# Dot products that read one operand from PSUM in place of SBUF, in a decoder step with expert lookups

**Profile.** How to read it: one execution, slowest core, us unless ns; L and a number is a source line. 1 busy time by engine, 2 the same in 40 slices (tenths; PEclk the granted TensorE clock), 3 DMA queues, 4 the chain that set the end, 5 groups by cost and what they waited for, 6 DMA issues and landing times. The chain is left out here.

```text
span 4612.5 us, 41301 instructions
## 1 busy us (share of the span) xinstructions
PE 3304.8 (72%) x11510; PEld 1835.1 (40%) x11510; DVE 2879.6 (62%) x5807; ACT 852.5 (18%) x2007; POOL 2617.6 (57%) x2244
## 2 busy tenths in 40 slices
PE   6945868847397789565787966787888424667776
PEld 2523553325154554352455425444554211222421
DVE  1236355638857639787774687876638887774353
ACT  1123110011242122113221221142112101011110
POOL 0026300037777657687775666767646687666574
PEclk8965978868599899787998988889999756789896
DMA  5524345469899989899998889999979899999995
GB/s 209 175 86 138 115 128 177 162 180 365 326 333 346 345 318 346 329 394 341 369 374 323 306 315 380 365 352 333 361 274 328 282 326 367 385 402 393 329 364 158
DMA packets 557822, 1372.35 MB, mean 298 GB/s; under 512 B 67034, under 2 KB 258787, under 8 KB 556396
## 3 DMA queue, kind: packets, MB, share of 16 engines
q0 software_dynamic: 306176, 1107.44, 65.2%
q1 hardware_dynamic: 232988, 245.48, 16.0%
q10 hardware_dynamic: 18432, 16.79, 1.1%
HBM read 1357.75 MB, written 11.95 MB: 297 GB/s over the span
## 5 line engine op out<-in xcount | busy, mean ns | idle before, releaser
L2460 POOL DMA_INDIRECT arena<-in_peer_u_dram,arena x1056 | 1296.0, 1227 | 855.1 <-POOLq L2455 468.7
L2568 PE MATMUL bank<-arena 128*128 128x512 f32 (+1 forms) x3144 | 1547.2, 639 | 240.9 <-PEq L2565 117.5
L2460 POOL DMA_INDIRECT arena<-in_peer_v_dram,arena x1056 | 1173.2, 1111 | 726.2 <-PE bank L2568 411.4
L2514 DVE CUSTOM_DVE_ANT_0 arena<-arena 128x1024 f32<-128x1024 f32 (+1 forms) x1056 | 1266.8, 1223 | 446.8 <-DMA arena<-in_peer_u_dram,arena 420.0
L2568 PEld LDWEIGHTS bank<-arena 128*128 128x128 f32 (+1 forms) x3144 | 592.4, 197 | 1040.7 <-issue 831.0
L2530 DVE SCALAR_TENSOR_TENSOR arena<-arena 128x1024 f32<-128x1024 f32 x262 | 336.3, 1284 | 249.1 <-DMA arena<-in_peer_v_dram,arena 232.7
L2551 ACT ACTIVATE arena<-arena 128x128 f32<-128x128 f32 (+1 forms) x786 | 289.2, 394 | 1094.6 <-PE bank L2568 755.8
L2187 POOL DMA_INDIRECT arena<-in_cache_sb_k_dram,arena x64 | 84.2, 1316 | 331.1 <-POOLq L2180 304.2
L817 PE MATMUL bank<-arena 128*128 128x256 f32 (+1 forms) x1024 | 239.5, 394 | 15.1 <-PEq L807 15.1
L817 PEld LDWEIGHTS bank<-arena 128*128 128x128 f32 x1024 | 198.9, 197 | 56.8 <-issue 28.0
L644 PE MATMUL bank<-arena 128*9 128x512 f32 x384 | 186.5, 644 | 27.8 <-PEq L642 14.9
(11 more groups left out here) (347 smaller groups left out, 3717.7 us busy)
## 6 DMA issues: line engine op xcount, KB each, us to landing
arena<-in_w_in_dram SPq DMA_DIRECT2D x52, 1024.0 KB, 12.9
arena<-in_w_ada_dram SPq DMA_DIRECT2D x24, 2048.0 KB, 9.7
arena<-in_w_out_dram SPq DMA_DIRECT2D x24, 1024.0 KB, 13.8
arena<-in_peer_wq_dram SPq DMA_DIRECT2D x24, 1024.0 KB, 16.4
arena<-in_peer_u_dram,arena POOLq DMA_INDIRECT x1056, 6.8
arena<-in_peer_v_dram,arena POOLq DMA_INDIRECT x1056, 6.2
arena<-in_cache_sb_k_dram SPq DMA_DIRECT2D x128, 128.0 KB, 3.9
arena<-in_cache_sb_v_dram SPq DMA_DIRECT2D x128, 128.0 KB, 4.9
```

Of the source, the lines that this page charges most:

```text
L2460: pool_.indirect_dma_start(G_[g % GR][0:b.parts, :], None, tables[0 if which == "u" else 1], bass.IndirectOffsetOnAxis(ap=b.index[:, n:n + ...
L2514: vec.tensor_tensor_reduce(row, row, b.h, 1.0, 0.0, ALU.mult, ALU.add, b.AV[0:b.parts, n:n + 1]).then_inc(freed_by_dve, 1)
L2568: last = pe_.matmul(ps[6 + i][0:b.rows, :], DG[owners[g][1] % NDG][0:b.parts, 0:b.rows], G_[g % GR][0:b.parts, i * GBLK:(i + 1) * GBLK], s ...
```

**Old kernel.**

- time, median of 3 runs: 4604.56 us (4598.83 to 4614.38)
- span of the profiled execution: 4612.5 us
- its TensorE / VectorE / ScalarE / GpSimd busy: 72% / 62% / 18% / 57%
- DMA: 1372 MB, 298 GB/s over the span
- gathers (queue q0): 1107 MB, 65.2% of 16 engines' span

**Computes.**

```python
def peer_ffn(h, wq, sub_keys, u_tab, v_tab):
    ...
    idx = jnp.take_along_axis(cand_i, pick, axis=-1).reshape(n, PEER_HEADS * PEER_TOPK)
    gate = jax.nn.softmax(top_s, axis=-1).reshape(n, PEER_HEADS * PEER_TOPK)
    ...
    def expert_block(args):
        xk, ik, gk = args
        act = jax.nn.gelu(jnp.einsum('nd,ned->ne', xk, u_tab[ik]).astype(jnp.float32), approximate=False)
        return jnp.einsum('ne,ned->nd', (gk * act).astype(v_tab.dtype), v_tab[ik])
```

**Change tried.** The eight PSUM banks are allocated as four pairs, so that two neighbouring banks are one tile of 1,024 floats a partition. For the tiles whose dots run while a free pair exists (tile a of every unit: banks 6 and 7, or banks 2 and 3 in the last unit; and tile b of the last unit: banks 4 and 5), ScalarE copies the token's row into the pair at dot 5, and dots 8 to 127 read it there. The first eight dots of these tiles, tile b of the other three units and the single tokens read SBUF as they did.

```diff
+COPY_AT = 5
+FROM_PSUM = 8
...
-        ps = [ctx.enter_context(nc.psum_tensor(f"bank{i}", [P, GBLK], F32)) for i in range(8)]
+        ps2 = [ctx.enter_context(nc.psum_tensor(f"banks{2 * i}{2 * i + 1}", [P, 2 * GBLK], F32))[:, :] for i in range(4)]
+        ps = [ps2[i // 2][:, (i % 2) * GBLK:(i % 2 + 1) * GBLK] for i in range(8)]
...
+        tokens_in_psum = sem("tokens_in_psum")
...
                     if which == "v":
                         b.every = ON_DVE_ALONE if last and len(phase) == 1 else ON_DVE
+                    elif b.sample:
+                        b.hp = None
+                    elif last:
+                        b.hp = ps2[1 + b.part]
+                    else:
+                        b.hp = ps2[3] if len(phase) == 1 else None
...
                         row = G_[g % GR][0:b.parts, :]
-                        vec.tensor_tensor_reduce(row, row, b.h, 1.0, 0.0, ALU.mult, ALU.add, b.AV[0:b.parts, n:n + 1]).then_inc(freed_by_dve, 1)
+                        if n == FROM_PSUM and b.hp is not None:
+                            vec.wait_ge(tokens_in_psum, 1).then_inc(tokens_in_psum, -1)
+                        h = b.hp if n >= FROM_PSUM and b.hp is not None else b.h
+                        vec.tensor_tensor_reduce(row, row, h, 1.0, 0.0, ALU.mult, ALU.add, b.AV[0:b.parts, n:n + 1]).then_inc(freed_by_dve, 1)
...
+                    if which == "u" and n == COPY_AT and b.hp is not None:
+                        if not last and b.turn > 0:
+                            act_.wait_ge(flushed, b.turn)
+                        for i in range(2):
+                            i_ = act_.copy(b.hp[:, i * GBLK:(i + 1) * GBLK], b.h[:, i * GBLK:(i + 1) * GBLK])
+                        i_.then_inc(tokens_in_psum, 1)
...
+            b.part = i
```

**Effect.** Change in run time: -0.66%.

The kernel took 4584.01 us (median of 5 runs, 4570.31 to 4587.64), beside 4610.52 us for the kernel before (5 runs, 4598.83 to 4620.44). The ratio is 0.9934, with a 95% interval of 0.9912 to 0.9955: faster by 0.7%, with 4579 us forecast. The profiled execution took 4578.06 us, its span is 4576.3 us.

What follows compares the result with a forecast made beforehand. The feed of expert rows was taken to bound the dots-alone stretch; of 294 us saved on gathers, at most near 150 us could be gained and a sixth stays: 4604.6 - 26 = 4579 us, between 4515 and 4615.

Steps and rivals of the forecast that it cites:

- What bounds the stretch: Where one tile's dots run alone: the feed of expert rows bounds, GpSimd issuing 92 gathers of 1,430 ns back to back.
- The gathers' saving: Gathers of the 600 dots given a PSUM operand: from 1.43 to about 0.94 us, 294 us of GpSimd time.
- The dots' length: The 600 dots that read PSUM on VectorE: they should keep their length.
- How much stays: Whole kernel: gain bounded near 150 us by VectorE's wait for gathers; transfers queue at the DMA engines instead.
- The sixth: Share of the bound near 150 us expected to stay as gain, 26 us.
- Where it stays: The gain's bound was taken over all 600 dots, 1,044 us of them, at 15%.
- The rival: DMA engines full, ScalarE's copies late: ninth dot stands some 5 us in each of five tiles, 4630 us; slower 0.13.

**Why the prediction was right.**

**The main cause.** The kernel got 0.7% faster because the gathers of expert rows got shorter. A dot that reads two tensors from SBUF holds off a gather that GpSimd starts inside it until the dot ends; a dot with one operand in PSUM doesn't. Before the change the gathers that started inside such a dot ended 0.81 us behind its end, and took 1.44 us (median of 602); after it, the 430 that start inside a PSUM dot take 0.94 us, and none over 0.95. With the copies, the wait and the paired banks kept and only the dots put back to SBUF, the ratio to the kernel before was 0.9994 (0.9969 to 1.0019), against 0.9934 (0.9912 to 0.9955) for the change. The Trainium skill has a rule for this in "SBUF — State Buffer", section "SBUF: two separate sides": VectorE and GpSimd share a pair of SBUF ports under an exclusive lock, which a VectorE operation with two SBUF inputs takes against a GpSimd operation that reads SBUF. This trace agrees, with 1.44 us for a held gather and 0.94 us for a free one; that the ports are what a held gather waits for, no run here shows.

**What bounds the stretch.** The prediction said that the feed of rows bounds it, with GpSimd issuing back to back. That holds for the second unit's stretch in which one tile's dots run alone, before the change: 171.4 us of gathers and 38.4 us of issue make 209.8 of 212.7 us.

```profile
L2460 POOL DMA_INDIRECT arena<-in_peer_u_dram,arena x128 | 171.4, 1339 | 56.6 <-issue 38.4 <-POOLq L2455 15.7 <-DVE arena L2514 2.6
```

In the first and third units' stretches the same sum is 193.9 of 229.8 us and 201.1 of 221.9 us, so there the feed is the larger part and not the whole. In the last unit's it is 217.3 of 220.4 us, and yet shorter gathers brought that stretch under 1 us (below). The harder test is the run with half the bytes gathered for the same 600 dots: with SBUF operands it took 4592.16 us, with PSUM operands 4485.11. The DMA engines, at a share of 0.74 in that stretch with SBUF operands, were not what ended it; the held-off gathers were.

**The gathers' saving.** Forecast were 294 us, from 1.43 to 0.94 us for 600 gathers. The length after is right (949 ns in the stretch that the row was read from). The saving over the run was 197 us, from 1296.0 to 1098.6, as 1.43 us is the mean of one piece of a stretch; over whole stretches of dots alone the mean was 1.27 to 1.40 us. The term was half as large again as what was measured, and did no harm, since little of it was taken to lie on the path.

**The dots' length.** Forecast as unchanged: 1,217 ns with a PSUM operand, 1,224 without.

**How much stays.** The prediction took a bound of 150 us, VectorE's wait for gathers over all five tiles, and let a sixth of it stay, 26 us; the medians differ by 26.5 us, and the profiles by 36.2. The sixth was worked out from no row, so that the number came out this near is luck; that little would stay was argued, and is right. The reason given, that transfers queue at the DMA engines instead, is half of it: VectorE's own dots are the other half, as three kernels show that leave out half of this work. With the dots alone cut to half, the first three units' stretches of dots alone changed by -5.8, +3.3 and -6.0 us; with the gathered rows alone cut to half, by -8.8, -15.3 and -16.2 us; with both, in one run, by -30.2, -31.3 and -34.2 us. So VectorE and the DMA engines end these stretches nearly together. Of the 197 us that GpSimd saved, most became waiting: its wait for dots to give buffers free rose from 62.5 to 269.8 us.

**Where it stays.** The prediction spread the gain over all five tiles. It came from three: the stretches of dots alone of the first three units lost 41.8 us, and with the last unit's dots put back to SBUF the kernel still had the whole gain, at 0.9943 (0.9917 to 0.9969) of the time before. In the last unit gathers got shorter too, 1.40 to 1.03 us in the dots alone, but that stretch went from 220.4 to 219.6 us. VectorE's wait for gathers there fell from 21.5 to 8.6 us, and one wait inside the single tokens' stages, which it walks between the dots, rose from 5.0 to 15.2 us (the lists of waits of that stretch, before and then after):

```profile
DVE arena L2514 <- DMA arena<-in_peer_u_dram,arena: 21.5, 19, 7.9
...
DVE arena L1963 <- DVEq L1961: 5.0, 1, 5.0
```

```profile
POOL arena L2470 <- DVE arena L2527: 63.4, 55, 17.0
...
DVE arena L1967 <- DVEq L1965: 15.2, 1, 15.2
...
DVE arena L2527 <- DMA arena<-in_peer_u_dram,arena: 8.6, 4, 8.0
```

That the one wait took what the other gave is read from these lists, and was not tried by itself. What else differs between the profiles comes and goes without the operand, and its cause is open: the last rows of the last unit were 10.4 us shorter than in the profile before, and as short, 192.9 us, with all dots back in SBUF; the third unit's mixed stretch was 13.3 us longer, and 414.8 us, below the 416.3 us before, in the kernel with only the last unit's dots put back, which has the same code there.

**The rival.** That ScalarE makes its copies late and the ninth dot stands: it didn't happen. The ten copies took 5.5 us of ScalarE in all. In each of the five tiles they had ended 8.8 to 18.6 us before the ninth dot started, and the kernel with the copies and without their use is no slower than the one before.

**What to carry to other kernels.**

Where GpSimd issues gathers while VectorE runs, look at the lengths of single gathers, not at their mean: if each long one ends a fixed time behind a VectorE operation's end, it was held off, and moving one of that operation's operands to PSUM can free it; here that cost nothing in the operation's length (1,217 against 1,224 ns). Before counting the freed time, ask what stands next: here VectorE and the DMA engines stood close behind, so that 197 us of GpSimd gave 26. To find coinciding limits, relieve each alone and then both; two small falls and one large one, as here, show it.

**What the runs showed of the hardware.**

The holding off depends on how many operands VectorE reads from SBUF, not on how long it reads. Before the change the 30 gathers that started inside a 128x2048 `TENSOR_TENSOR` of two SBUF operands (L2295) were all held, ending 0.82 us behind its end (median), while the 30 that started inside a 128x2048 `TENSOR_REDUCE` of one operand (L2298), with most often 1.31 us of it still to run, took 0.94 to 0.95 us. All 17 that started inside `TENSOR_TENSOR` operations of 128x512 with one PSUM operand (L1427, L1428) took 0.94 to 0.95 us as well. (Gathers with less than 0.18 us of the operation left are not counted here.)

A held gather costs the dots around it nothing. The timeline of the kernel before:

```profile
1963.59 1.22 DVE L2514 CUSTOM_DVE_ANT_0 arena<-arena 128x1024 f32<-128x1024 f32 x1
1963.83 1.79 POOL L2460 DMA_INDIRECT arena<-in_peer_u_dram,arena  x1 [0.30 <-issue]
...
1964.73 1.22 DVE L2514 CUSTOM_DVE_ANT_0 arena<-arena 128x1024 f32<-128x1024 f32 x1
```

The gather ends at 1965.62 us, 0.81 us behind the first dot's end; the next dot starts at 1964.73 all the same and takes 1.22 us, as nearly every dot does. The 600 dots of 128 tokens that started while a gather was on GpSimd, with 0.3 us of it at least to come, took 1,223 ns on average, the 424 others 1,222.

Which of the two waits is settled in the dot's first 0.04 us. In the kernel before, 27 gathers started in the first 0.035 us of a dot with two SBUF operands (18 of them in the single tokens' dots). They weren't held and took 0.94 us or less; the dot took 1.25 to 1.29 us in place of 1.22. The 433 that started later, with over 0.3 us of the dot left, were all held, the earliest of them 0.03 us in. A free one:

```profile
1388.84 1.29 DVE L2514 CUSTOM_DVE_ANT_0 arena<-arena 128x1024 f32<-128x1024 f32 x1 [1.08 <-DMA arena<-in_peer_u_dram,arena]
1388.87 0.94 POOL L2460 DMA_INDIRECT arena<-in_peer_u_dram,arena  x1 [0.30 <-issue]
```

So a gather that comes this early delays the dot too, but by 0.07 us at most, and not for the 0.94 us that it takes. The Trainium skill ("SBUF — State Buffer", section "SBUF: two separate sides") has whichever of the two starts first keep the shared ports for its whole instruction, and the other fully blocked. For gathers that start later in a dot these traces agree, as they were held to its end; for dots that start while a gather runs they differ, with 1,223 ns and no wait.
